# Hybrid backbone on eight cores: the Fourier mixer's matmuls placed between the attention's units, gates ahead of projections in the merge

**Profiler page.** The page is one execution under the profiler, slowest core; times in us unless marked ns, Lnnn a source line. Parts: engine busy times, 40 slices in busy tenths (PEclk is TensorE's granted clock), DMA queues, the critical chain, the costliest instruction groups (busy, mean ns, idle before and its releaser), DMA issues.

```text
span 2078.3 us, 29414 instructions; the slowest of 8 cores (2055.1 to 2078.3 us)
## 1 busy us (share of the span) xinstructions
PE 1776.3 (85%) x10708; PEld 886.5 (43%) x10840; DVE 754.5 (36%) x1125; ACT 723.8 (35%) x1098; POOL 365.9 (18%) x415
## 2 busy tenths in 40 slices
PE   5396477987997999999978747798799889999999
PEld 3153244643443444444434324464344334444454
DVE  1537461541454431111126656044245433111111
ACT  3534577331222531111135358733222244111111
POOL 1026220511111000100001732042111100010000
PEclk8698568578999999999999957756899989999999
DMA  9900639726434434424552050930743343634461
GB/s 211 224 18 1 82 42 170 142 32 81 46 31 56 54 50 61 61 28 42 62 117 87 3 81 11 154 128 1 91 44 33 40 59 43 79 45 45 50 101 56
DMA packets 230203, 143.53 MB, mean 69 GB/s; under 512 B 103536, under 2 KB 214000, under 8 KB 230064
## 3 DMA queue, kind: packets, MB, share of 16 engines
q0 software_dynamic: 194096, 99.26, 39.2%
q1 hardware_dynamic: 35968, 42.38, 6.6%
HBM read 219.38 MB, written 21.50 MB: 116 GB/s over the span
## 4 chain that ended last, share of the span: by engine, by line
PE 74%; DVE 8%; ACT 6%; DMA 5%; issue 4%; another core or an unknown queue 1%; POOL 0%; DVEq 0%; ACTq 0%; SPq 0%; POOLq 0%
PE bank L1168 22%; PE bank L1116 12%; PE bank L1184 11%; PE bank L1108 4%; PE bank L1137 4%; PE bank L851 2%; PE bank L837 2%; DMA wb_u<-w_out 2%; ACT PT_u L1349 2%; DMA xtmp_u<-xin 1%; PE bank L1078 1%; DMA wb_u<-w_in 1%; PE bank L1035 1%; PE bank L920 1%
## 5 line engine op out<-in xcount | busy, mean ns | idle before, releaser
L1168 PE MATMUL bank<-hT_u,wb_u 128*128 128x512 bf16 x2068 | 453.8, 379 | 2.3
L1168 PEld LDWEIGHTS bank<-hT_u,wb_u 128*128 128x128 bf16 x2112 | 206.5, 98 | 249.2 <-issue 0.8
L1116 PE MATMUL bank<-hT_u,wb_u 128*128 128x512 bf16 x1130 | 259.2, 383 | 5.5 <-DMA wb_u<-w_in 4.3
L1184 PE MATMUL bank<-hid_u,wb_u 128*128 128x512 bf16 x1034 | 232.3, 379 | 1.1
L1912 DVE TENSOR_TENSOR hid_u<-bank,fsl_u 128x512 bf16<-128x512 f32 x132 | 90.9, 691 | 348.5 <-ACT fsl_u L1498 348.5
L1498 ACT ACTIVATE fsl_u<-bank 128x512 bf16<-128x512 f32 x132 | 78.6, 597 | 354.8 <-PE bank L1168 354.0
L1349 ACT ACTIVATE PT_u<-bank 128x1024 bf16<-128x1024 f32 x176 | 171.8, 1031 | 34.4 <-PE bank L837 30.2
L1478 ACT ACTIVATE sg_u<-bank 128x512 f32<-128x512 f32 x144 | 86.0, 597 | 278.3 <-PE bank L1116 276.6
L1116 PEld LDWEIGHTS bank<-hT_u,wb_u 128*128 128x128 bf16 x1152 | 113.5, 99 | 144.8 <-issue 11.9
L1184 PEld LDWEIGHTS bank<-hid_u,wb_u 128*128 128x128 bf16 x1056 | 103.3, 98 | 119.6
L1246 ACT ACTIVATE nsq_u<-xT_u 128x512 bf16<-128x512 f32 x96 | 59.1, 627 | 191.7 <-DVE xT_u L1918 104.5
(11 more groups left out here) (201 smaller groups left out, 2190.3 us busy)
## 6 DMA issues: line engine op xcount, KB each, us to landing
wb_u<-w_f POOLq DMA_DIRECT2D x44, 512.0 KB, 7.7
wb_u<-w_ada POOLq DMA_DIRECT2D x20, 1024.0 KB, 20.0
xs<-xT_u SPq DMA_DIRECT2D x6, 2048.0 KB, 27.1
xT_u<-xs SPq DMA_DIRECT2D x6, 2048.0 KB, 16.9
wb_u<-w_in POOLq DMA_DIRECT2D x48, 256.0 KB, 5.5
wb_u<-w_f POOLq DMA_DIRECT2D x16, 704.0 KB, 7.9
wb_u<-c_dft1k POOLq DMA_DIRECT2D x8, 1024.0 KB, 10.5
xtmp_u<-xin SPq DMA_DIRECT2D x12, 512.0 KB, 8.6
```

The costliest lines, as they stand in the source:

```text
L1116: mm = pe.matmul(banks[(6 * i + 3 + gi) % 8][:], lhsT=gv[:, k, gi * 128:(gi + 1) * 128], rhs=self.hT[:, k, tok], start=(k == 0), stop=(k = ...
L1168: mm = pe.matmul(banks[(2 * i + gv) % 8][:], lhsT=wv[:, k, c0:c0 + 128], rhs=self.hT[:, k, tok], start=(k == 0), stop=(k == 7))
L1184: mm = pe.matmul(banks[FBANK[g % 5]][:], lhsT=wv[:, k, :], rhs=self.hid[:, k, nt * 512:(nt + 1) * 512], start=(k == 0), stop=(k == 21))
```

**Old kernel.**

- median of 3 runs: 2073.59 us (2072.53 to 2075.31)
- profiled execution: 2079.83 us
- its span, slowest core (core 2): 2078.3 us
- spans of the eight cores: 2055.1 to 2078.3 us
- busy: TensorE, VectorE, ScalarE, POOL: 1776.3, 754.5, 723.8, 365.9 us
- chain that ended last: TensorE 74%, VectorE 8%, ScalarE 6%, DMA 5%

**Computes.**

```python
h = _rmsnorm(x, norm1_g) * (1 + scale1) + shift1
z = h @ w_in
qa, ka, va, qm, km, vm, om, gm, fu, bg = jnp.split(z, ...)
attn = _attend(qa, keys, vals)                       # 8 heads x 64
hm, st_f, st_b = _mlstm_bidir(qm, km, vm, gm, ...)   # 4 heads x 64, two directions
hm = sigmoid(om) * rmsnorm(hm)
fo = _fourier(fu)          # Re(FFT2) over positions and 64 channels, 4 groups
g_a, g_m, g_f = jnp.split(jax.nn.sigmoid(bg), 3, axis=-1)
merged = g_a * (attn @ w_pa) + g_m * (hm @ w_pm) + g_f * (fo @ w_pf)
x = x + gate1 * (merged @ w_out)
h2 = _rmsnorm(x, norm2_g) * (1 + scale2) + shift2
x = x + gate2 * ((silu(h2 @ w_fg) * (h2 @ w_fv)) @ w_ffn_out)
```

**Change tried.** The stage `fourier` and its barrier go. Its matmuls become groups ("fills") that TensorE issues after given units of the attention, in a list `FILL`: the projection after units 0 to 5, the tiles of the channel transform after units 6 to 20, the short position transforms after 14 and 16, the long ones in 8 groups (one for each table and block of channels) after 22 to 26 and 42 to 48. The transposes of the attention's result, now two tiles to a bank, and the slabs stand in the same list. All fills use banks 6 and 7 in turn, and VectorE empties each of them. The gates' passes are cut into 18 pieces at units 9 to 51. POOL fetches the second pair of position tables after its first gate copies. Slabs move: layer 0 has 7 in attention and 5 in `mcore`, layer 1 has 5 and 3. In the merge a step computes its gates first; the first gate piece and the projection weights are fetched during `mcore`; the output projection's weights have two buffers of their own, fetched behind the fourth gate piece; the residual is read back after `mpost`. The final states are written out before that.

```diff
-STAGES = ["qkv", "attn", "mcore", "mpost", "fourier"]
+STAGES = ["qkv", "attn", "mcore", "mpost"]
-ADA_ATT = {10 + 10 * n: 4 + n for n in range(8)}
-ADA_MEM = {2 + 2 * n: (1, n) for n in range(4)}
+FILL_A = [(n, "u", n) for n in range(6)] + [
+    (6, "ab", 0), (7, "ab", 1), (7, "tr", 0), (8, "ab", 2), (9, "ab", 3), (10, "ab", 4), (11, "ab", 5), (11, "tr", 1), (12, "ada", 4),
+    (13, "ab", 6), (14, "d256", 0), (15, "ab", 7), (16, "d256", 1), (17, "ab", 8), (18, "ab", 9), (19, "ab", 10), (20, "ab", 11),
+    (22, "d1k", 0), (23, "d1k", 1), (25, "d1k", 2), (26, "d1k", 3), (28, "ada", 5)]
+FILL_Z = [(51, "tr", 2), (52, "tr", 3)]
+FILL_E = [(NU, "tr", 4), (NU, "tr", 5)]
+FILL = [FILL_A + [(32, "ada", 6), (44, "d1k", 4), (45, "d1k", 5), (47, "d1k", 6), (48, "d1k", 7)] + FILL_Z
+        + [(56, "ada", 7), (62, "ada", 8), (68, "ada", 9), (75, "ada", 10)] + FILL_E,
+        FILL_A + [(42, "d1k", 4), (43, "d1k", 5), (45, "d1k", 6), (46, "d1k", 7)] + FILL_Z
+        + [(55, "ada", 6), (62, "ada", 7), (70, "ada", 8)] + FILL_E]
+ADA_MEM = [{1: (0, 11), 3: (1, 0), 5: (1, 1), 7: (1, 2), 9: (1, 3)}, {1: (1, 9), 3: (1, 10), 5: (1, 11)}]
+GATE_AT = {10 * (n // 4) + 9 + 2 * (n % 4): n for n in range(18)}
...
@@ weights: order of the slots
-        seq += [("wqk", l), ("wv", l)] + [("ada", l, s) for s in ADA_ATT.values()]
...
+        seq += [("wqk", l), ("wvf", l)] + ALOADS[l] + [("ada",) + a for a in ADA_MEM[l].values()] + [("wom", l)]
+        seq += [("wg", l, 0), ("wpa", l), ("wpmf", l)] + [("wg", l, j) for j in range(1, 8)]
...
@@ SP: read back the residual
-            n = BAR[l, "attn"]
+            n = BAR[l, "mpost"]
...
@@ POOL
+            self.pool_ada(pool, l, 4)
+            self.pool_dft(pool, l, 0)
+            self.pool_ada(pool, l, 5)
             if l == 0:
+                self.pool_ada(pool, l, 6)
+            self.pool_gates(pool, l, 1)
+            self.pool_dft(pool, l, 1)
+            for n in ((7, 8) if l == 0 else (6,)):
+                self.pool_ada(pool, l, n)
+            self.pool_gates(pool, l, 2)
...
+            for j in range(1, 4):
+                self.pool_wg(pool, l, j)
+            pool.wait_ge(self.end_pe, BAR[l, "mpost"])
...
             for h in range(2):
+                pool.dma_start(out=self.wob[h][:].rearrange("p (k c) -> p k c", c=512),
...
+            for j in range(4, 8):
+                self.pool_wg(pool, l, j)
...
@@ POOL, in mcore after step i
+            if (l, i) == (0, 2):
+                self.pool_ada(pool, *ADA_MEM[0][9])
+            if (l, i) == (0, 4):
+                self.pool_om(pool, l)
+            if (l, i) in ((0, 6), (1, 2)):
+                self.pool_wg(pool, l, 0)
+            if (l, i) in ((0, 8), (1, 4)):
+                self.pool_pa(pool, l)
+            if (l, i) in ((0, 10), (1, 6)):
+                self.pool_pmf(pool, l)
...
@@ TensorE, attention
+        def fill(kind, n):
+            g = FILLS[l][kind, n][0]
+            bk = banks[6 + g % 2]
+            if g >= 2 and not (kind == "d1k" and n % 2 == 1):
+                emptied(*GROUPS[l][g - 2])
...
+            elif kind == "d1k":
+                pc, c, cs = n // 4, n // 2 % 2, n % 2
...
+                if c == 0:
+                    self.pe_weight(pe, ("dft", l, pc, cs))
...
         for u in range(NU):
             if u + 2 < NU:
                 scores(u + 2)
...
             values(u)
...
+            for at, kind, n in FILL[l]:
+                if at == u:
+                    fill(kind, n)
...
@@ TensorE, merge: for each step i
+                for gi in range(3):
...
+                if i == 0:
+                    self.pe_weight(pe, ("wpa", l))
+                    self.pe_weight(pe, ("wpmf", l))
+                for n, (wmat, nk, src) in enumerate([(wpa, 4, self.attnT), (wpm, 2, self.hmT), (wpf, 2, self.foT)]):
...
+            pe.wait_ge(self.d_wo[h], 16 * (l + 1))
...
@@ ScalarE, attention
-            if (i, j) == (8, 7):
+            if u == 17:
...
@@ VectorE, attention
+        for u in range(NU):
+            i, j = UNITS[u]
+            if j == AITEMS[i]["nun"] - 1:
+                normalise(i)
+            for at, kind, n in FILL[l]:
+                if at == u and (kind, n % 2) != ("d1k", 0):
+                    taken(kind, n)
+            if u in GATE_AT:
+                self.dve_gates(dve, l, GATE_AT[u])
+        taken("tr", 4)
+        taken("tr", 5)
```

More of the change, by code:

```diff
@@ L67, with _fills @@
 NU = len(UNITS)
-ATR0 = [0, 2, 4, 8, 12]
-ADA_ATT = {10 + 10 * n: 4 + n for n in range(8)}
-ADA_MEM = {2 + 2 * n: (1, n) for n in range(4)}
+FILL_A = [(n, "u", n) for n in range(6)] + [
[3 rows of a table added]
+FILL_Z = [(51, "tr", 2), (52, "tr", 3)]
[5 more added lines that the diff above has]
+ADA_MEM = [{1: (0, 11), 3: (1, 0), 5: (1, 1), 7: (1, 2), 9: (1, 3)}, {1: (1, 9), 3: (1, 10), 5: (1, 11)}]
+def _fills():
+    out, count = [], 0
+    for l in range(DEPTH):
+        table, g = {}, 0
+        for _, kind, n in FILL[l]:
+            if kind == "d1k" and n % 2 == 0:
+                table[kind, n] = (g, None)
+                continue
+            if kind == "ada":
+                table[kind, n] = (g, 12 * l + n + 1)
+            else:
+                count += 1
+                table[kind, n] = (g, count)
+            g += 1
+        out.append(table)
+    return out
+GATE_AT = {10 * (n // 4) + 9 + 2 * (n % 4): n for n in range(18)}
 EXTRA = [("v", n) for n in range(6)] + [("g", n) for n in range(6)] + [("c", n) for n in range(12)]
@@ L80 @@
 SILU_T = {8: [0], 9: [1], 11: [2, 3]}
+FILLS = _fills()
+GROUPS = [[k for k in FILLS[l] if FILLS[l][k][1] is not None] for l in range(DEPTH)]
 ADA_IDX = {(l, s): 12 * l + s for l in range(DEPTH) for s in range(12)}
@@ L856, in values, with emptied @@
             mm.then_inc(self.a_pv, 1)
-        def transposes(sw):
-            it = AITEMS[4 * sw]
-            pe.wait_ge(self.a_nm, it0 + 4 * sw + 4)
-            tbv = banks[6][:].bitcast(BF16).rearrange("p (i c) -> p i c", c=128)
-            for lt in range(it["LB"] // 128):
-                pe.wait_ge(self.a_cp, seen["tr"])
-                for c in range(4):
-                    mm = pe.transpose(out=tbv[:, c, :], in_=self.atok[sw % 2][:, lt, c * 128:(c + 1) * 128], identity=self.identb[:])
-                mm.then_inc(self.a_tr, 1)
-                seen["tr"] += 1
+        def emptied(kind, n):
+            pe.wait_ge(self.ada_ev if kind == "ada" else self.x_ev, FILLS[l][kind, n][1])
@@ L1350, in exps @@
                            scale=0.125).then_inc(self.a_ex, 1)
-        def copies(sw):
-            it = AITEMS[4 * sw]
-            for lt in range(it["LB"] // 128):
-                act.wait_ge(self.a_tr, 12 * l + ATR0[sw] + lt + 1)
-                tile = it["q0"] // 128 + lt
-                act.copy(out=self.attnT[:, :, tile * 128:(tile + 1) * 128],
-                         in_=self.banks[6][:].bitcast(BF16).rearrange("p (i c) -> p i c", c=128)[:, 0:4, :]).then_inc(self.a_cp, 1)
         for u in range(NU):
             exps(u)
-            i, j = UNITS[u]
-            if (i, j) == (8, 7):
+            if u == 17:
                 act.wait_ge(self.g_ab, l + 1)
@@ L1747, in dve_gates @@
             ins.then_inc(self.g_neg, 1)
-        if item == 12:
+        if piece == 16:
             dve.wait_ge(self.g_a, 2 * l + 2)
@@ L1868, in dve_mpost @@
         dve.wait_ge(self.d_om, 64 * (l + 1))
-    def dve_fourier(self, dve, l):
-        for t in range(0, TILES, 2):
-            dve.wait_ge(self.f_ab, 12 * l + t + 1)
-            dve.tensor_copy(out=self.ABt[:, t, :], in_=self.banks[(6 + t) % 8][:]).then_inc(self.f_ad, 1)
     def dve_merge(self, dve, l):
@@ L1879, in dve_merge @@
             n = 120 * l + 5 * i
-            pb = [self.banks[(6 * i + b) % 8] for b in range(3)]
+            pb = [self.banks[(6 * i + 3 + b) % 8] for b in range(3)]
             if n > 0:
```

427 lines of the change are left out of this document (208 added, 219 removed).

**Estimate beforehand.** TensorE and late weights were taken to bound the second half of the mixers. -123.3 removed, +13.6 and +15.0 in attention, +4.0 and +3.4 in the rest gave -87.3, from 2073.6 to 1986 us; range 1958 to 2015.

**After the run.** Run time went down by 3.2%.

The changed kernel took 2008.89 us (the median of 2006.66, 2007.89, 2009.89 and one execution of 2241.43), the kernel before beside it 2073.32; without the 2241.43 the ratio is 0.9684 [0.9665, 0.9703], so 3.2% faster. Forecast was 1986 in a range of 1958 to 2015. Its profiled execution took 2006.66 us, with a span of 2005.1 on the slowest core, core 6 (1992.2 to 2005.1 over the eight).

A forecast was written before the change was run, and what follows sets the result against it.

The forecast's parts named there:

- removed behind the recurrence: Both layers after the recurrence: Fourier stage, its barrier and the weight waits go, merge lasts 168.0 us; 123.3 us saved.
- attention and tail, layer 0: Layer 0 attention with the moved Fourier matmuls: last values 16.6 us later, tail gives 3.0 back, net 13.6.
- attention and tail, layer 1: Layer 1 attention: one slab less and two units more behind the position tables than layer 0; 15.0 us longer.
- recurrence: slabs, POOL, scales: Recurrence of both layers: added slabs cost 4.0 us, POOL's weight issues and the scales derived at the end 3.4.
- Its extra 1 MB is last in POOL's first batch and is hidden by normalisation: Start of the kernel: the Fourier projection's weights, sharing a slot with the mLSTM values, cost no time.
- Units 0 to 5 and 21 to 28: Layer 0 attention, two blocks set by TensorE's units and dense groups: 17.0 us and 14.0 us.
- Units 6 to 20: Layer 0 attention: VectorE's emptying of banks in order sets the block at 20.0 us; TensorE and ScalarE need 17.
- Units 29 to 45: Layer 0 attention: position tables issued at 293.5 land at 305.7 and 312.8; TensorE stands at unit 44, block ends at 315.4.
- the rival with tables in time: Attention: position tables arrive early enough that the hole at unit 44 is gone; 1960 us in all, chance 0.17.
- the rival of still later tables: Attention: VectorE passes keep POOL from its work, second table lands 5.3 us later in each layer; 1997 us, chance 0.12.
- Units 46 to 87: Layer 0 attention: 42 units at 0.92 us plus groups, turns, transposes and slabs; 45.5 us.
- a late merge weight: Upper bound of the range: first merge weight late by the old 10.6 us, with later tables some 29 us, 2015.

The follow-up runs named there:

- experiment 8: Changed kernel with the output projection's weights fetched only after the merge's last matmul: 2048.49 and 2047.98 us, ratio 0.987 to the kernel before.
- experiment 2: Changed kernel with the mLSTM values' weights fetched ahead of those for the convolution's inputs: 1999.48 us, ratio 0.9727 to the kernel before.
- experiment 5: Changed kernel with one matmul of eight in each group of the Fourier projection and long position transform: attention 125.0 / 120.5 us; no whole time given.
- experiment 4: Changed kernel with VectorE's absolute value as its first gate piece instead of its fourth: 2001.26, 2002.71 and 2006.68 us, ratio 0.9654 to the kernel before.
- experiment 7: Changed kernel with ScalarE emptying every second tile of the channel transform, 6 a layer: ratio 0.9759 to the kernel before.
- experiment 1: Changed kernel with the second pair of position tables fetched ahead of POOL's gate copies: 1989.15 us, ratio 0.9668 to the kernel before.
- experiment 9: Changed kernel with position tables ahead of gate copies, mLSTM values' weights first and absolute value first: 1971.5 to 1976.38 us, ratio 0.9491 to the kernel before.
- experiment 3: Changed kernel with position tables ahead of gate copies and mLSTM values' weights first: 1978.77 and 1979.54 us, ratio 0.96 to the kernel before.

**Why the prediction was near, and where it failed.**

Against the two profiled executions the span fell by 73.2 us (2078.3 to 2005.1) where the sum said 87.3. Term by term, from the stages of these two cores:

| term | forecast | measured |
|---|---|---|
| removed behind the recurrence | -123.3 | -123.2 |
| attention and tail, layer 0 | +13.6 | +20.1 (24.0 - 3.9) |
| attention and tail, layer 1 | +15.0 | +21.8 (25.9 - 4.1) |
| recurrence: slabs, POOL, scales | +7.4 | +3.0 |
| up to the end of `qkv` | 0 | +5.1 |

That is 14.1 of the 22.9 us by which the time missed. The other 8.7 lie between executions: the profiled one of before took 6.5 more than its median, that of after 2.2 less than its own. The sum of terms was read on the slowest core of an execution above the median (its merges took 180.0 and 179.8 us, the medians of the cores are 178.5 and 176.5), and then taken off the median: the removed part is 115.9 by the medians.

- *What is removed:* right, in mechanism and size. The merge lasts 168.4 on the profiled core where 168.0 was forecast, nothing waits for weights, and experiment 8 shows that the early fetch is what took the wait for the output weights away.
- *"Its extra 1 MB is last in POOL's first batch and is hidden by normalisation":* wrong, and it is 0.5 MB. The values' weights are in the same slot with the same semaphore, and TensorE needs them first of this batch, so its wait ends with the added half (108.9 us; the first of the two had landed at 102.1). Cost 7.6 us by the medians; experiment 2 took it back by an earlier place in the queue.
- *Units 0 to 5 and 21 to 28* (these blocks by the starts of the values, layer 0 of the profiled core): 16.4 and 14.5 where 17.0 and 14.0 were forecast. In the second block the number hides that VectorE's scans, which this term left out, are close behind TensorE (experiment 5).
- *Units 6 to 20:* 24.3 instead of 20.0, and the step "20.0 sets it", VectorE's row of banks, failed. TensorE waited for VectorE for 0.8 us between 247 and 271; ScalarE waited for one pass that stood behind others, and the clock fell in the hole. In experiment 4 the reordered passes gained 1.9 and 1.2 us of the block with the same work; taking six banks from VectorE in experiment 7 gained 1.1 and 0.3, where a row of banks that sets the pace would have given some 3.
- *Units 29 to 45:* 35.0 instead of 34.1, with cause, place and landing times as forecast; experiment 1 confirms the cause. Without this wait 9.3 and 10.4 us come back, not the 13 each that the rival with tables in time had: the units that no longer wait go at 1.2 GHz in part. VectorE's passes did not hold the loads back, so the rival of still later tables fell; the tables were issued at 302.77 beside a VectorE pass that began at 302.04, and landed as the loads of the earlier trace rows did. The trap that I weighed there (the Trainium skill, SBUF — State Buffer, section "SBUF: two separate sides") is stated for a VectorE instruction in a 2-port mode, such as an fp32 copy; the pass here is a scalar_tensor_tensor with two inputs, so these landings do not try it.
- *Units 46 to 87:* 47.8 instead of 45.5: I had put every unit at 2.4 GHz, and the window shows 0.84. In layer 1 the five blocks took 16.9, 23.6, 15.1, 37.4 and 46.2.
- *The recurrence* was charged too much: 7.4 where 3.0 was measured on these cores and 2.0 by the medians. No run separates the slabs from POOL's issues.
- *Luck.* The overcharge of the recurrence hid 4.4 us of what the attentions were short of, 13.3 in the two. The upper end of the range was made up of still later tables and a late merge weight. The tables' block was only 0.9 us longer than forecast and no merge weight was late; the time lies inside because other terms, `qkv` and units 6 to 20 above all, used up that room.

**What to carry to other kernels.**

The 28.9 us of matmuls moved into the attention made it 21.9 and 26.9 us longer, and only 9.7 and 13.5 once three places in queues were changed (experiment 9). So look for the one load or pass in another engine's queue that now holds up the moved work, as a new place in that queue is free: here three such places were worth 32 us, half as much as the change itself. When two loads share a buffer and a semaphore, the first user waits for both, whatever it needs. Read a sum from the same core as the time it is taken from, or take the stages' medians over all cores.

**What the runs showed of the hardware that was not expected.**

Two neighbouring cores can lose clock in a dense stage while the rest keep it. In experiment 3 the merge of layer 0 took 195.5 and 196.7 us on cores 2 and 3 and 167.2 to 168.4 on the others. The same window on core 2 and on core 0:

```profile
474.00:640.00 166.00, 166.00 (x649) 69.49 (x648) 67.33 (x100) 36.42 (x61) 19.30 (x22) 0.83 0.48 53
```

```profile
474.00:640.00 166.00, 165.05 (x753) 75.08 (x768) 80.50 (x120) 43.97 (x73) 23.23 (x27) 1.00 0.58 66
```

TensorE is busy all through on both; what differs is PEclk, and with it how much was done. Six of the eight cores had 1.00 from 500 to 600 us, all of them in the merge. Why a pair is chosen was not tried.
